# A decoder layer on eight cores: the mixer projection read out between two score tiles, fewer filler matmuls at the end, last experts weighed in pairs

## Chip, cores and metric

The kernel runs on the 8 cores of one Trainium2 chip. Every core computes the output rows of 64 of the 512 tokens; the cores do not exchange data. The metric is the device time of the slowest core in microseconds (us). Before the change it is 323.61 us, the median of three runs (323.46 to 324.28).

## The reference, cut to what matters

One decoder layer, float32, sequence 512, width 1024:

```
proj  = h @ w_in                         # q, six k/v parts, gates, z
k_cmp, v_cmp = compress(kc, pe, w1, w2)  # gelu(blocks @ w1) @ w2, 31 blocks of 32 tokens
o_cmp, o_slc, o_win = nsa_attention(...) # softmax(q k + bias) v over blocks, selected, window
mix   = concat(gated sum of the three, pool_mixer(z)) @ w_out
h     = layer_norm(ALPHA * h + mix)
q     = h @ wq                           # PEER: 8 heads, 2 sides
top 16 of each side -> top 16 of the 256 sums -> 16 expert rows per token and head
act   = gelu(h . u[expert])              # one dot product per expert
ffn   = sum over 128 experts of gate * act * v[expert]
out   = layer_norm(ALPHA * h + ffn)
```

pool_mixer averages z over causal windows of 2, 4, 8 and 16 tokens, subtracts z, and multiplies with one 128x128 matrix per group. "The mixer projection" below is the product of the pooled rows with z's part of w_in.

## The kernel before, in words

Each engine has its own program, written in order by hand; semaphores tie the programs together. Nothing is reordered by a planner.

**Head.** TensorE (PE) begins with `KEEP_WARM_FIRST` filler matmuls on zeros (L968), which compute nothing. Then come the projections of keys and values, in eight chunks of the width. Each chunk arrives by a DMA on SyncE's (SP's) queue; ScalarE (ACT) writes the high float16 half of it (`chunk_high`, L395 and L396), VectorE (DVE) the low half (`chunk_low`, L556), and PE multiplies three times (`three`, L949 to L951). After chunk 0 PE builds the line of position biases (`bias_line`, L962), which needs the one-hot table loaded on ACT's queue; DVE copies the line to memory on the chip after its second `chunk_low` (L570, L571), ACT sends it out by DMA after its third `chunk_high` (L403), and reads it back, skewed, as the bias tiles (L410). Those are first used by DVE's `scores(0)` (L600).

**Middle.** There are eight score tiles (step 0 to 7). For each PE multiplies (`scores`, L1041), DVE adds the bias and takes the maximum (`scores`, L600), ACT takes the exponential, DVE scales the rows (`rescale`, L608 to L615, a pair of steps at a time), PE transposes in four parts (`transposes`, L1064), and ACT (even steps) or DVE (odd steps) copies the result out of PSUM (`copy_pT`, L448 and L646). PE computes the mixer projection (L1105) between steps 5 and 6. DVE copies it out (`z_evac`, L668), PE transposes it (L1116), DVE copies that to yT (L671). `compress(0)` and `compress(1)` (L1016, 64 matmul records each) compute the hidden layer of the block compression, for keys and for values. They reuse the PSUM banks 7 and 6 of the mixer projection and its transposes, and so must come after the two copies. `hidden_rows` (L652) and `hidden_columns` (L1022) turn the hidden layer round. Then follow the mixer's group matrices (L1130), the compressed keys and values, the attention outputs, the output projection (L1156) in four pairs of weights, the first normalization, and the queries of the expert search (L1201).

**Gathers.** DVE finds the experts of each head group (`top_pairs`), four groups of 16. GpSimd (POOL) starts an indirect DMA per expert (L920), which brings 128 rows of u and v of 8 KB each into one of 12 slots; a slot is used again once its v row has been added. DVE computes the dot products (`dots`, L803), four at a time (`BATCH`), then ACT applies gelu (L515), DVE multiplies with the gates (L814), and ACT writes a diagonal matrix per expert (L522), with which PE adds the weighted v rows to one PSUM bank (`add_row`, L1244, four matmul records per expert). Every second expert is added on DVE instead (L825), but of the last eight experts none. The last four experts have their u rows fetched first (L938), then their v rows, the very last in two halves (L933).

**Tail.** In the last group PE runs fillers (`warm`, L956) behind its experts from the fourth on: 5 after each of experts 4, 6, 8, 9 and 10, and 14 after expert 11. Experts 12 to 15 follow. Then come statistics (L688), the second normalization (L859, L862) and the output DMA (L384).

## Time and profile before

| | |
|---|---|
| median of three runs | 323.61 us |
| the profiled execution, in all | 327.22 us |
| its span, slowest core (core 1) | 325.4 us |
| spans of the eight cores | 318.9, 325.4, 316.0, 321.1, 317.3, 318.4, 315.7, 321.7 us |
| PE, DVE, ACT, POOL busy on core 1 | 58%, 61%, 20%, 30% |
| bytes moved by DMA on core 1 | 96.35 MB, mean 296 GB/s |

Times in the trace count from the first instruction of a core. "PEclk" and "clock" are the granted TensorE clock as a share of 2.4 GHz: 1.00 is 2.4 GHz, 0.50 is 1.2 GHz. In a row of the timeline the bracket at the end says how long the engine had been idle before it, and what ended that.

### The profile page before, as it was taken

To read this page: it belongs to the slowest core of one execution; us is meant where nothing else is said; L and a number is where in the kernel's file an instruction comes from. 1 tells how busy PE (TensorE), PEld (TensorE's weight loads), DVE (VectorE), ACT (ScalarE), POOL (GpSimd) and SP (SyncE) were. 2 spreads that over 40 slices of the span, in tenths; PEclk is the share of its full clock that TensorE was granted. 3 is DMA by queue.
4 is the path that set the end of the run, shared out by engine and by line. 5 is a ranking of instruction groups with operands and counts; after the bars stand their busy time and mean duration, and the time that the engine had idled before them with its cause. 6 is when DMAs were issued, how large, how long until landed. Compare 5 with 4: busy or idle time off the path is not lost.

```text
span 325.4 us, 3312 instructions; the slowest of 8 cores (315.7 to 325.4 us)
## 1 busy us (share of the span) xinstructions
PE 187.8 (58%) x1055; PEld 88.9 (27%) x1055; DVE 197.0 (61%) x454; ACT 63.6 (20%) x161; POOL 97.6 (30%) x95
## 2 busy tenths in 40 slices
PE   7799999599989499240339340233440440444891
PEld 2244767398436255000004100000000000010230
DVE  2463706722133878888887788888764765764603
ACT  4344115513312302221101021100000000000310
POOL 0008941000000770432046621056414414581000
PEclk9789999879999956966557955575556556558598
DMA  8999979999970499999999999999999999999901
GB/s 196 322 321 292 314 194 283 324 341 333 346 283 2 150 294 322 341 346 342 344 341 341 345 338 343 303 348 338 339 342 344 345 334 342 344 335 309 369 13 32
DMA packets 17508, 96.35 MB, mean 296 GB/s; under 512 B 3880, under 2 KB 4137, under 8 KB 7124
## 3 DMA queue, kind: packets, MB, share of 16 engines
q0 software_dynamic: 9808, 67.11, 60.7%
q1 hardware_dynamic: 7030, 27.90, 26.7%
q10 hardware_dynamic: 654, 1.14, 1.5%
q8 instruction: 8, 0.13, 0.2%
q14 instruction: 8, 0.07, 0.1%
HBM read 95.61 MB, written 0.28 MB: 295 GB/s over the span
## 4 chain that ended last, share of the span: by engine, by line
PE 37%; DMA 26%; DVE 22%; issue 5%; POOL 3%; ACT 3%; DVEq 3%; ACTq 0%; POOLq 0%
DMA c<-in_uv,picks 23%; DVE c L803 9%; PE bank L1244 5%; DVE c L825 4%; PE bank L949 3%; PE bank L951 3%; PE bank L950 3%; PE bank L1201 3%; POOL c L920 3%; PE bank L1016 3%; DMA c<-in_onehot 3%; PE bank L1156 2%; PE bank L956 2%; PE bank L1041 1%; PE bank L1105 1%
## 5 line engine op out<-in xcount | busy, mean ns | idle before, releaser
L920 POOL DMA_INDIRECT ab<-in_uv,picks x40 | 44.8, 1121 | 123.4 <-DVE picks L744 55.9
L1244 PE MATMUL bank<-ab,c 128*64 128x512 f32 x96 | 37.2, 916 | 70.7 <-ACT c L522 70.7
L803 DVE CUSTOM_DVE_ANT_0 c<-ab,cmp_in 128x1024 f32<-128x1024 f32 x44 | 53.9, 1225 | 21.7 <-DMA ab<-in_uv,picks 14.5
L1244 PE MATMUL bank<-c 128*64 128x512 f32 x48 | 20.4, 983 | 43.5 <-ACT c L522 43.5
L1244 PEld LDWEIGHTS bank<-ab,c 128*64 128x64 f32 x96 | 8.0, 189 | 95.7 <-ACT c L522 83.2
L803 DVE CUSTOM_DVE_ANT_0 c<-c,cmp_in 128x1024 f32<-128x1024 f32 x20 | 24.5, 1225 | 11.7 <-DMA c<-in_uv,picks 8.5
L920 POOL DMA_INDIRECT c<-in_uv,picks x20 | 20.5, 1026 | 34.1 <-PE bank L1244 29.8
L515 ACT ACTIVATE picks<-picks 128x4 f32<-128x4 f32 x16 | 3.3, 206 | 121.4 <-DVEq L805 121.4
L825 DVE SCALAR_TENSOR_TENSOR c<-ab,picks,c 128x1024 f32<-128x1024 f32 x19 | 24.4, 1284 | 2.6 <-issue 0.5
L1244 PEld LDWEIGHTS bank<-c 128*64 128x64 f32 x48 | 4.0, 201 | 56.5 <-ACT c L522 50.6
L1201 PE MATMUL bank<-c,kT 128*64 128x256 f32 x128 | 18.5, 454 | 0.0
L949 PE MATMUL bank<-ab,c 128*128 128x512 f16 x32 | 13.2, 414 | 1.2 <-DVE ab L556 1.2
L688 DVE BATCH_NORM_STATS2 picks<-bank 128x6 f32<-128x256 f32 x4 | 1.5, 423 | 20.4 <-PE bank L1244 10.5
L1201 PEld LDWEIGHTS bank<-c,kT 128*64 128x64 f32 x128 | 10.8, 167 | 9.4 <-issue 6.6
L950 PE MATMUL bank<-ab,c 128*128 128x512 f16 x32 | 13.1, 410 | 0.0
L951 PE MATMUL bank<-ab,c 128*128 128x512 f16 x32 | 13.1, 410 | 0.0
L600 DVE CUSTOM_DVE_ANT_0 ab<-bank,bias 128x512 f32<-128x512 f32 x8 | 5.1, 689 | 12.2 <-PE bank L1041 12.2
L956 PE MATMUL bank<-pack_at 128*128 128x384 f16 x53 | 12.0, 370 | 0.0
L938 POOL DMA_INDIRECT ab<-in_uv,picks x7 | 9.4, 1349 | 8.0 <-PE bank L1244 6.3
L522 ACT ACTIVATE c<-pack_at,picks 128x64 f32<-128x64 f32 x36 | 10.3, 339 | 5.2 <-DVEq L816 5.2
L825 DVE SCALAR_TENSOR_TENSOR c<-c,picks 128x1024 f32<-128x1024 f32 x8 | 10.3, 1285 | 1.0
L1016 PE MATMUL bank<-c,cmp_in 128*64 128x128 f32 x128 | 9.7, 325 | 0.0
(194 smaller groups left out, 318.8 us busy)
## 6 DMA issues: line engine op xcount, KB each, us to landing
c<-in_units SPq DMA_DIRECT2D x20, 1024.0 KB, 19.2
ab<-in_first SPq DMA_DIRECT2D x8, 512.0 KB, 11.4
ab<-in_units SPq DMA_DIRECT2D x1, 1024.0 KB, 17.9
bias<-bias_line ACTq DMA_DIRECT2D x2, 512.0 KB, 19.0
ab<-in_uv,picks POOLq DMA_INDIRECT x49, 21.3
pack_bt<-in_pack_b SPq DMA_DIRECT2D x1, 466.0 KB, 14.1
own<-in_xown SPq DMA_DIRECT2D x1, 320.0 KB, 15.0
c<-in_uv,picks POOLq DMA_INDIRECT x20, 24.6
```

The source lines that it names most:

```text
L522: done = nc.scalar.activation(diag[:, n % DIAGS], eye2_t[:], ACTF.Copy, scale=weight[:, i, k:k + 1])
L803: nc.vector.tensor_tensor_reduce(out=junk, in0=slot(n)[:, 0], in1=h, scale=1.0, scalar=0.0, op0=ALU.mult, op1=ALU.add, accum_out=dot[:, i, ...
L825: nc.vector.scalar_tensor_tensor(out=acc, in0=slot(n)[:, 1], scalar=weight[:, i, k:k + 1], in1=acc, op0=ALU.mult, op1=ALU.add)
L920: pool.indirect_dma_start(out=slot(n).rearrange("p a d -> p (a d)"), out_offset=None, in_=uv, in_offset=bass.IndirectOffsetOnAxis(ap=first ...
L938: pool.indirect_dma_start(out=slot(n)[:, part], out_offset=None, in_=rows_of_4k, in_offset=bass.IndirectOffsetOnAxis(ap=at[:, k:k + 1], ax ...
L949: mm(ps, a[0], b[0], start=start, stop=False)
L950: mm(ps, a[0], b[1], start=False, stop=False)
L951: return mm(ps, a[1], b[0], start=False, stop=stop)
L956: mm(bank[into][:, 0:2 * A_GATES], warm_w, warm_x, start=True, stop=True)
L1016: done = mm(bank[HID_BANKS[kv]][rows(half), 0:P], cmp_in[:, kv, i], w[:, at:at + P], start=i == 0, stop=i == PAIRS_IN_BLOCK - 1)
L1201: done = mm(bank[PQ_BANKS[i % 2]][rows(half), 0:2 * P], hT[:, c], w[:, at:at + 2 * P], start=n == 0 and m == 0, stop=n == GROUP_UNITS - 1 ...
L1244: done = mm(bank[FFN_BANK][rows(half)], diag[:, (at - 1) % DIAGS], slot(n)[:, 1, cols], start=False, stop=(i, k) == LAST)
```

## The change

Four places of the programs change; what is computed does not.

1. Head: 13 fillers instead of 10; ACT does four `chunk_high` and DVE three `chunk_low` before the bias line is handled, one more each.
2. Middle, DVE: `rescale(1)`, then the mixer copy, come before the score tiles 6 and 7; the yT copy follows those; `rescale(2)` and `(3)` and `hidden_rows(0)` come before the first `copy_pT`. PE: after the scores 6 and 7 it transposes the mixer projection and runs `compress(0)`, then the transposes of steps 0 and 1, `hidden_columns(0)`, steps 2 and 3, `compress(1)`, steps 4 to 7. ACT: the Gelu table is loaded before `copy_pT(0)`, and `copy_pT(2)` moves behind the first hidden gelus.
3. Tail, fillers: 1 after each of experts 8, 9 and 10 instead of 5, and 6 after expert 11 instead of 14. Those behind experts 4 and 6 stay 5.
4. Tail, weights: in the last group experts 12 and 13 get their gelu, gate product and diagonals as soon as their two dot products are there, and 14 and 15 after theirs, in place of all four at once.

```diff
-KEEP_WARM_FIRST, KEEP_WARM = 10, (5, 4, 8, 2)
+KEEP_WARM_FIRST, KEEP_WARM = 13, (5, 4, 8, 2)
+    def batches(i):
+        return range(BATCHES + (i == HG - 1))
+    def span(i, b):
+        start = BATCH * b if b < BATCHES else LAST_PAIR
+        return start, LAST_PAIR if i == HG - 1 and b == BATCHES - 1 else min(start + BATCH, TOPK)
...
-        for c in range(3):
+        for c in range(4):
             chunk_high(c)
         act.wait_ge(frev_sb, 1)
...
         chunk_low(1)
+        chunk_low(2)
         dve.wait_ge(frev_ps, 1)
...
         rescale(0)
+        rescale(1)
+        dve.wait_ge(z_done, 1)
+        nc.vector.tensor_copy(z_rows, bank[Z_BANK][:, 0:2 * P]).then_inc(z_evac, 1)
         scores(6)
         scores(7)
-        rescale(1)
-        rescale(2)
-        rescale(3)
-        dve.wait_ge(z_done, 1)
-        nc.vector.tensor_copy(z_rows, bank[Z_BANK][:, 0:2 * P]).then_inc(z_evac, 1)
-        copy_pT(1)
         dve.wait_ge(zT_ps, 1)
...
+        rescale(2)
+        rescale(3)
+        hidden_rows(0)
+        copy_pT(1)
         copy_pT(3)
-        hidden_rows(0)
...
         scores(6)
         scores(7)
-        transposes(0)
-        transposes(1)
-        transposes(2)
-        transposes(3)
         pe.wait_ge(z_evac, 1)
...
         compress(0)
+        transposes(0)
+        transposes(1)
+        hidden_columns(0)
+        transposes(2)
+        transposes(3)
+        pe.wait_ge(zT_evac, 1)
+        compress(1)
         transposes(4)
         transposes(5)
-        hidden_columns(0)
-        pe.wait_ge(zT_evac, 1)
-        compress(1)
...
-                    warm(KEEP_WARM[0] if k < TOPK - 2 * BATCH else 5 if k < TOPK - BATCH - 1 else 14, LATE_WARM_BANK)
+                    warm(KEEP_WARM[0] if k < TOPK - 2 * BATCH else 1 if k < TOPK - BATCH - 1 else 6, LATE_WARM_BANK)
```

## Rows read from the trace of the kernel before

**Rows 1.** The view of the cores: span and mean granted clock.
```profile
core 1: 325.4 us, clock 0.738
core 2: 316.0 us, clock 0.762
core 7: 321.7 us, clock 0.749
```

**Rows 2.** Timeline of POOL, first gather of core 1, then of core 2.
```profile
106.25 1.15 POOL L920 DMA_INDIRECT ab<-in_uv,picks  x1 [55.94 <-DVE picks L744]
...
99.90 1.15 POOL L920 DMA_INDIRECT ab<-in_uv,picks  x1 [50.13 <-DVE picks L744]
```

**Rows 3.** Windows, core 1: stretch, engines' busy us, PEclk, DMA share, GB/s.
```profile
96.00:97.00 1.00, 0.74 (x5) 0.24 (x2) 0.88 (x4) 0.01 (x1) 0.00 (x0) 1.00 0.11 45
110.00:111.00 1.00, 0.00 (x0) 0.00 (x0) 0.88 (x4) 0.98 (x3) 0.73 (x2) 1.00 0.41 82
...
130.00:300.00 170.00, 57.67 (x168) 15.07 (x166) 125.91 (x245) 18.82 (x55) 65.89 (x57) 0.61 0.99 339
```

**Rows 4.** Timeline of PE, core 1, middle: start, us, line, idle before.
```profile
57.44 1.13 PE L1041 MATMUL bank<-kT,q_sb 64*128 64x512 f32 x4
...
60.95 1.10 PE L1064 MATMUL bank<-pack_at,ab 128*128 128x128 f32 x8 [1.36 <-DVE ab L615]
64.22 0.69 PE L1116 MATMUL bank<-pack_at,z_all 128*128 128x128 f32 x2 [2.18 <-DVE z_all L668]
64.84 6.01 PE L1016 MATMUL bank<-c,cmp_in 128*64 128x128 f32 x64
...
71.91 3.71 PE L1016 MATMUL bank<-c,cmp_in 128*64 128x128 f32 x64
...
76.59 1.00 PE L1130 MATMUL bank<-yT,pack_bt 128*128 128x64 f32 x8
```

**Rows 5.** Timeline of PE, core 2: the first compression.
```profile
59.12 5.38 PE L1016 MATMUL bank<-c,cmp_in 128*64 128x128 f32 x64
```

**Rows 6.** Timeline of DVE, core 1, middle.
```profile
49.36 0.69 DVE L600 CUSTOM_DVE_ANT_0 ab<-bank,bias 128x512 f32<-128x512 f32 x1 [8.36 <-PE bank L1041]
...
58.71 0.69 DVE L600 CUSTOM_DVE_ANT_0 ab<-bank,bias 128x512 f32<-128x512 f32 x1 [1.70 <-PE bank L1041]
...
62.48 0.16 DVE L608 RECIPROCAL picks<-picks 128x2 f32<-128x2 f32 x1
...
63.75 0.42 DVE L668 COPY z_all<-bank 128x256 f32<-128x256 f32 x1
```

**Rows 7.** The chain that ended last, core 1, tail: start, us, what.
```profile
302.60 1.98 PE bank L1244 x4
304.57 1.72 PE bank L956 x5
306.29 1.91 PE bank L1244 x4
308.19 1.09 PE bank L956 x5
...
312.22 2.38 PE bank L956 x14
314.60 3.61 PE bank L1244 x16
```

**Rows 8.** Windows, core 1: last bytes of DMA; a stretch of L1244 alone.
```profile
310.00:312.00 2.00, 2.00 (x11) 0.60 (x9) 0.00 (x0) 0.26 (x1) 0.00 (x0) 1.00 0.02 8
...
264.20:267.60 3.40, 2.82 (x8) 0.76 (x8) 3.05 (x3) 0.52 (x2) 0.07 (x1) 0.51 0.98 323
267.60:271.00 3.40, 0.47 (x3) 0.00 (x0) 1.98 (x4) 0.00 (x0) 2.86 (x3) 0.99 1.02 364
```

**Rows 9.** Timeline of ACT, core 1, tail: diagonals of the last four.
```profile
307.89 1.06 ACT L522 ACTIVATE c<-pack_at,picks 128x64 f32<-128x64 f32 x4 [0.32 <-DVEq L816]
```

**Rows 10.** Timeline of PE, head: core 7, then core 1.
```profile
1.18 4.45 PE L968 MATMUL bank<-kT 128*128 128x512 f16 x10 [1.18 <-DVE kT L565]
7.88 0.58 PE L949 MATMUL bank<-ab,c 128*128 128x512 f16 x1 [2.26 <-DVE ab L556]
...
13.09 1.25 PE L962 MATMUL bank<-c 33*8 33x288 f32 x4
...
11.26 1.84 PE L962 MATMUL bank<-c 33*8 33x288 f32 x4 [2.08 <-DMA c<-in_onehot]
```

More of the change, by code:

```diff
@@ L70 @@
 BATCHES = TOPK // BATCH
+LAST_PAIR = TOPK - BATCH // 2
 AB_SLOTS, SLOTS = 8, 12
@@ L288, in w_parts, with batch_of @@
         return [key_w[:, c, part, n * P:(n + 1) * P] for part in range(2)]
+    def batches(i):
[3 more added lines that the diff above has]
+        return start, LAST_PAIR if i == HG - 1 and b == BATCHES - 1 else min(start + BATCH, TOPK)
+    def batch_of(i, k):
+        return BATCHES if i == HG - 1 and k >= LAST_PAIR else k // BATCH
     def by_dve(i, k):
@@ L403, in _ @@
         act.dma_start(frev_d, frev).then_inc(frev_out, 16)
-        for c in range(3, KC - 1):
+        for c in range(4, KC - 1):
             chunk_high(c)
@@ L453, in _ @@
         v_out(1)
+        nc.scalar.activation(root_t[:], eps_t[:], ACTF.Gelu)
         copy_pT(0)
-        copy_pT(2)
-        nc.scalar.activation(root_t[:], eps_t[:], ACTF.Gelu)
         for kv in range(2):
@@ L466, in _ @@
             done.then_inc(hid_done, 1)
-            copy_pT(2 * kv + 4)
+            for s in (2, 4) if kv == 0 else (6,):
+                copy_pT(s)
         nc.scalar.activation(root_t[:], eps_t[:], ACTF.Exp)
@@ L512, in weights @@
         def weights(i, b):
-            four = slice(BATCH * b, BATCH * (b + 1))
-            act.wait_ge(dot_done, TOPK * i + BATCH * (b + 1))
+            four = slice(*span(i, b))
+            act.wait_ge(dot_done, TOPK * i + span(i, b)[1])
             nc.scalar.activation(gelu[:, i, four], dot[:, i, four], ACTF.Gelu).then_inc(gelu_done, 1)
             act.wait_ge(weight_done, BATCHES * i + b + 1)
-            for k in (k for k in range(BATCH * b, BATCH * (b + 1)) if not by_dve(i, k)):
+            for k in (k for k in range(*span(i, b)) if not by_dve(i, k)):
                 n = used(i, k)[1] - 1
@@ L538, in _ @@
         for i in range(HG):
-            for b in range(BATCHES):
+            for b in batches(i):
                 if b == BATCHES // 2 and i + 2 < HG:
@@ L571, in _ @@
         nc.vector.tensor_copy(frev[:, FREV // 2:], bank[7][0:HEADS, 0:FREV // 2]).then_inc(frev_sb, 1)
-        for c in range(2, KC):
+        for c in range(3, KC):
             chunk_low(c)
@@ L798, in dots @@
         def dots(i, b):
-            for k in range(BATCH * b, BATCH * (b + 1)):
+            for k in range(*span(i, b)):
                 n = TOPK * i + k
@@ L807, in weights @@
         def weights(i, b):
-            four = slice(BATCH * b, BATCH * (b + 1))
+            four = slice(*span(i, b))
             if b == 0:
@@ L818, in add_rows @@
         def add_rows(i, b):
-            for k in (k for k in range(BATCH * b, BATCH * (b + 1)) if by_dve(i, k)):
+            for k in (k for k in range(*span(i, b)) if by_dve(i, k)):
                 n = TOPK * i + k
@@ L843, in _ @@
         for i in range(HG):
-            for b in range(BATCHES):
+            for b in batches(i):
                 if b == BATCHES // 2 and i + 2 < HG:
@@ L1236, in add_row @@
             n = TOPK * i + k
-            pe.wait_ge(diag_done, BATCHES * i + k // BATCH + 1)
+            pe.wait_ge(diag_done, BATCHES * i + batch_of(i, k) + 1)
             if (i, k) != LAST:
```

## The prediction

> **What bounds the kernel now.** I read the view of the cores first [rows 1]. Core 1 is the slowest at 325.4 us, core 2 takes 316.0. Nearly ten microseconds lie between cores that run one program, so something early or late differs, and the reader should ask where. The first gather answers most of it [rows 2]: core 1 starts it at 106.25 us, core 2 at 99.90, 6.35 apart. From that start to the end of the span it is 219.1 us on core 1 and 216.1 on core 2. So the span is a front of 100 to 106 us and a rest that is about the same wherever it starts.
>
> The windows say why the rest is so stiff [rows 3]: from 130 to 300 us the DMA engines are busy 0.99 of the time at 339 GB/s, while PE is busy 58 of 170 us. The gathers are bound by bytes. Ahead of them DMA has almost nothing to do: in 96 to 97 us its share has fallen to 0.11, the weights being there, and at 110 to 111 it is 0.41 and rising. A front that ends earlier therefore starts the gathers earlier by as much, with some 14 us of empty DMA to close on core 1. This gives the rule for the sum: what the front saves on its chain arrives at the end in full, what is saved between 115 and 300 us arrives nowhere, and what is saved after the last bytes land (DMA share 0.02 from 310 us on [rows 8]) arrives again.
>
> In the front the chain of waits is nearly all PE. So I looked in PE's timeline for brackets with idle time, and found the largest ones around 60 us [rows 4]. In the tail the chain is PE without a gap from 302.60 to 318.21 us [rows 7], and part of that are fillers.
>
> **Middle, what it costs now.** On core 1 the scores of steps 6 and 7 begin at 57.44 and the group matrices of the mixer at 76.59: 19.15 us [rows 4]. In it PE is idle 1.36 us for the rescaled rows of step 2 and 2.18 us for the mixer copy. DVE does that copy last, at 63.75, after three rescales [rows 6], though its input is ready at 57.4. A third cost hangs on these two. The first compression takes 6.01 us, the second, the same 64 records, 3.71 [rows 4]: the first ran mostly at 1.2 GHz, after PE had stood idle, the second at 2.4. That is 2.3 us. On core 2 the first takes 5.38 [rows 5], so there it is 1.7.
>
> **Middle, after.** DVE is free at 57.01, since it was idle 1.70 us before 58.71. rescale(1), whose exponentials are long done, costs 1.27 (62.48 to 63.75), so the mixer copy starts at 58.28 and ends at 58.70 [rows 6]. It fits into DVE's idle time: scores(6) starts at about 58.8 as now. PE ends its scores at about 58.50, waits 0.25, transposes the mixer (0.4 at full clock), and starts compress(0) at about 59.4 in place of 64.84. From there I lay the pieces end to end at full clock: compress(0) 3.65 to 63.1; steps 0 and 1 1.05, hidden column 0.2, steps 2 and 3 1.05 to 65.4; compress(1) 3.65 to 69.1; steps 4 to 7 2.1 to 71.2; the second hidden column must wait for DVE, which copies step 5 and then the hidden rows, to about 71.3; the group matrices at 71.4. Against 76.59 that is 5.2 us. What could be late next: the two remaining rescales end on DVE at about 63.2, compress(0) at 63.1, and the first rows of steps 0 and 1 are ready before; hidden_rows(0) ends at 63.6, needed at 64.2; yT's copy is done at 60.6, needed at 65.4. ACT loads its table in the shadow of compress(0) and must have copied step 0 by 69.1; it has done so by about 64.5. All these have half a microsecond or more. Weights are no limit, as DMA is through by 96 and PE waited for none of them. Where the clock cost is the 1.7 of core 2 the gain is some 0.6 less or, if the low stretch there partly lay elsewhere, 4.3. If the clock cost did not go at all, 2.9. I take 5.0.
>
> SP's queue passes the same waits sooner: the sub keys and wq(1) wait for the mixer's transpose, wq(2) and wq(3) for compress(1). The loads are issued some 5 us earlier into a queue that is full anyway, so the last weight lands as before, at about 96. I cost this at nothing; if it pushed a weight that PE needs, the cover would be the 14 us of empty DMA.
>
> **Tail, fillers.** The rows give two prices of a filler: 1.72/5 = 0.34 us at low clock and 2.38/14 = 0.17 at full; and of an expert: 1.91 to 1.98 low, 3.61/4 = 0.90 full [rows 7]. After expert 8 four fillers go (1.72 becomes 0.34, 1.38 saved), after 9 four (1.09 becomes 0.34, 0.75), after 10 four (0.68), after 11 eight (1.36): 4.2 us. Against this stands the clock. The group of 1.09 behind expert 9 is dearer than 5 x 0.17 = 0.86, so its first 0.46 us were still at 1.2 GHz: the clock came back at about 308.6. Without the fillers expert 10 begins at 302.60 + 1.97 + 0.34 + 1.91 + 0.34 = 307.16, and until 308.6 it runs at half speed: 1.4 us, 0.7 lost. Net 3.5 us. PE would then reach expert 12 at about 311.1 and be through at 314.7 in place of 318.21. Do the data allow it? The last bytes land before 311 [rows 8], the last expert is due at 313.8. Diagonals are ready at 308.95 [rows 9]. PE stays the bound. At most the data would allow some 3 us more.
>
> **Tail, pairs.** Splitting the last four adds one gelu, one gate product and the waits between (the bracket of rows 9 shows 0.32 of such waiting, and the same again falls on DVE). Dots 14 and 15 move back by about 0.6 us, and the last diagonals to 309 or 309.6. PE needs the first of them at 311.0 either way, so this part is worth nothing here, and costs nothing. Its bounds are 0.6 lost, and 0.6 gained if PE ever got there first.
>
> **Head.** On core 7 the ten fillers end at 5.5, PE is idle 2.26 us, and its first real matmul starts at 7.88 in a stretch at 1.2 GHz. The twelve matmuls of chunk 0 last to 13.09 [rows 10], 0.43 us apiece. At full clock (0.215 apiece, as the other half of the price) they would take 2.6. Three more fillers carry PE to about 6.7 us at low clock and cut the idle time to 1.2. If this brings the clock up before 7.9 it is worth up to 2.6 us on that core; if not, nothing. Where chunk 0 is early, at 6.4, fillers that run past that cost at most 0.3. Core 1's trouble is another: PE waits for the one-hot table until 11.26, and the fillers do nothing for it. I take 0.8 for the slowest core, between 0 and 2.6 and nearer to nothing, since only part of the cores are in core 7's position. The extra chunk ahead of the bias line delays the line by one low half and one high half, 0.7 us or so. The bias tiles have slack: DVE's first scores waited for PE, not for them [rows 6]. Zero, at worst 1.
>
> **The sum.** For the profiled execution, 327.22 us in all with a span of 325.4: 5.2 + 3.5 off core 1 is 318.5. That execution is 3.6 us over the median, and core 1's late table is why. Core 7, with 321.7 + 1.8 around it = 323.5, stands where the median of 323.61 is. From the median: 323.6 - 5.0 - 3.5 - 0.8 = 314.3. With the ends of each term: 323.6 - 4.3 - 3.0 = 316.3 and 323.6 - 5.2 - 3.8 - 2.6 = 312.0.
>
> **Rivals.**
>
> (A) As summed, 312 to 316.5. Chance 0.74.
>
> (B) The clock falls in the middle all the same. Steps 0 to 7 are now transposed in two runs of 2.1 to 2.4 us each, and the low clock that compress(0) met on core 1 came after PE had done little but 1.10 us of transposes and idle time [rows 4]. If it is the transposes that don't hold the clock, a low stretch of the present kind comes back between 63 and 72 us and costs what it costs now, 1.7 to 2.3, or twice that with one behind each run: 316.0 to 318.2. For it: the fall did follow transposes. Against: it followed idle time just as well, and the steps 4 to 7 of now, beside the compressions, ran at full clock. Chance 0.09. The Trainium skill, TensorE: Matmul & The Clock Gate, Part 4 (PE-mode transpose), speaks for B: a transpose does not count as PE activity in the way that a matmul does. By that rule the forecast is about 317, without it 314.3; the rows here can't tell the two apart.
>
> (C) The fillers were what brought the clock back at 308.6, and the fp32 matmuls of the experts alone don't. Then experts 8 to 15 all run at 1.91: 15.3, with nine fillers 3.1, from 302.60 to 321.0, 2.8 later than now in place of 3.5 sooner: 320.6. Against it stand two stretches [rows 8]: in 264.2 to 267.6 PE did nothing but L1244, busy 2.82 of 3.40 us at 0.51, and in the next stretch the clock is 0.99. Chance 0.05.
>
> (D) The front's gain is lost in the gathers: they start earlier and land no earlier. For it, only that DMA is the bound; against it, cores 1 and 2 differ by 6.35 us in their start and hold 219.1 and 216.1 from there, so an earlier start has been an earlier end. 323.6 - 3.5 = 320.1, the head's part being lost too. Chance 0.06.
>
> (E) Slower. The new order of the middle is a chain of small pieces at low clock: once the clock falls at about 59 us it does not come back before the queries, as in the gather stage, where the mean is 0.61 [rows 3]. 27 us of front work at half speed cost 13.5: 323.6 - 9.3 + 13.5 = 327.8. It decides from 18.6 us of low clock on, where the added 9.3 eats all of the gain. Against it: in the front PE is nearly always busy, in the gather stage a third of the time. Chance 0.04.
>
> The remaining 0.02 are cases between.
>
> **From these to the numbers.** The likeliest case gives 314.3. A range from 311.9 to 318.2 holds A, B and some of what lies beyond; C, D and E are left out above it. A measurement of this kernel tells about 0.3% (1 us) from no change. Faster by more than that: A to D, 0.94. Within: 0.02. Slower: E and some room for what I don't see, 0.04.
>
> **What would show it.** Middle: PE's idle bracket before L1116 falls from 2.18 to about 0.25, that before L1064 disappears, compress(0) takes 3.7 us on every core, and from the start of L1041 at step 6 to L1130 it is 14.0 us. Each core's first gather is then 4.3 to 5.2 us earlier, relative to its L1105. B shows as L1016 or L1064 at twice their duration with PEclk 0.5 between 60 and 72 us. Tail: PE without a gap from expert 8 on, and 12.1 us from there to the end of L1244 instead of 15.6; C shows as the last x16 group of L1244 taking 7.6 us. Pairs: the last dot product 0.6 us later behind the one of expert 13 than now, and no idle bracket of PE behind the diagonals. Head: on cores with a late chunk 0, L949 spaced by 0.21 us instead of 0.43. D shows as gathers that start earlier and the same time of the last landing. The prediction is wrong in its main step if the gap from the first gather to the span's end grows by more than it shrank in the tail.

## The result and the profile after

The changed kernel took 313.78 us (median of 4 runs, 313.10 to 314.61); the kernel before took 323.94 beside it (323.46 to 324.54). The ratio is 0.9686 with an interval of 0.9655 to 0.9718. Forecast were 314.3 and a range of 311.9 to 318.2. The total is met to 0.5 us, the terms behind it less well: the middle is worth up to 1 us more than I took, the head probably about 1 us more, the tail in this execution about 1 us less. The experiments sort that out. A few executions of the experiments, 1.5% or more over the fastest of the same kernel and most of them with one die at a lower granted clock, are left out of all times and ratios below.

The view of the cores comes first again: span and mean granted clock, changed kernel.

```profile
core 5: 311.7 us, clock 0.736
core 6: 308.6 us, clock 0.749
```

Before, 9.7 us lay between the fastest and the slowest core [rows 1]; now it is 3.1. Core 1, which was last with 325.4, takes 311.0. The slowest is now core 5, and its execution took 313.46 us in all.

The first gather on POOL, core 5 and then core 1, changed kernel (start, duration, line, idle time before and what ended it):

```profile
95.96 1.15 POOL L934 DMA_INDIRECT ab<-in_uv,picks  x1 [45.79 <-DVE picks L758]
...
94.96 1.15 POOL L934 DMA_INDIRECT ab<-in_uv,picks  x1 [45.01 <-DVE picks L758]
```

In [rows 2] these stood at 106.25 and 99.90. All eight cores now start between 94.8 and 96.2. From the slowest core before to the slowest after, the span shrank by 13.8 us: 10.3 up to the first gather (106.25 to 95.96), and the other 3.5 from there to the last expert's end (211.9 to 208.4). By the times the gain is 10.2 us, since the profiled execution of before was 3.6 over its median, as the prediction noted.

Now the middle. Timeline of PE, core 5, changed kernel (start, us, line, tiles, count):

```profile
53.17 1.13 PE L1055 MATMUL bank<-kT,q_sb 64*128 64x512 f32 x4
54.40 0.44 PE L1126 MATMUL bank<-pack_at,z_all 128*128 128x128 f32 x2
54.77 3.71 PE L1030 MATMUL bank<-c,cmp_in 128*64 128x128 f32 x64
58.41 1.09 PE L1078 MATMUL bank<-pack_at,ab 128*128 128x128 f32 x8
59.34 0.27 PE L1036 MATMUL bank<-pack_at,q_rows 128*128 128x128 f32 x1
59.45 1.04 PE L1078 MATMUL bank<-pack_at,ab 128*128 128x128 f32 x8
60.42 3.71 PE L1030 MATMUL bank<-c,cmp_in 128*64 128x128 f32 x64
64.06 1.97 PE L1078 MATMUL bank<-pack_at,ab 128*128 128x128 f32 x16
66.14 0.33 PE L1036 MATMUL bank<-pack_at,q_rows 128*128 128x128 f32 x1
66.30 1.01 PE L1144 MATMUL bank<-yT,pack_bt 128*128 128x64 f32 x8
```

Set it beside [rows 4]. There is no bracket with idle time left. Both compressions take 3.71 us, where the first took 6.01. From the start of the scores of steps 6 and 7 to the group matrices it is 66.30 - 53.17 = 13.13 us against 19.15. DVE, same core, shows why PE need not wait:

```profile
53.93 0.42 DVE L678 COPY z_all<-bank 128x256 f32<-128x256 f32 x1
54.44 0.69 DVE L614 CUSTOM_DVE_ANT_0 ab<-bank,bias 128x512 f32<-128x512 f32 x1
```

The mixer copy ends at 54.35, PE's scores at 54.30, and the next instruction of PE starts at 54.40. Windows over this stretch and over the gathers, core 5 (stretch, sum; PE, PEld, DVE, ACT, POOL busy; PEclk, DMA share, GB/s):

```profile
52.00:58.00 6.00, 5.90 (x90) 4.73 (x88) 5.44 (x19) 2.81 (x6) 0.00 (x0) 1.00 0.97 294
58.00:64.00 6.00, 6.00 (x91) 5.55 (x87) 2.21 (x5) 2.38 (x7) 0.00 (x0) 1.00 0.99 323
64.00:70.00 6.00, 5.89 (x59) 5.13 (x55) 1.99 (x4) 3.48 (x9) 0.00 (x0) 1.00 1.00 329
...
130.00:290.00 160.00, 54.27 (x156) 13.93 (x156) 118.17 (x232) 16.71 (x51) 62.21 (x54) 0.58 0.99 338
```

The granted clock is 1.00 through the middle. The gathers still run at a DMA share of 0.99 and 338 GB/s, as in [rows 3]: the front's gain arrives at the end because the stiff stretch was moved, not changed.

The tail: the chain that ended last, core 5, changed kernel; PE's timeline of the last fillers and experts on core 0; and the row of core 5's own timeline that compares with it:

```profile
291.52 1.97 PE bank L1258 x4
293.50 0.43 PE bank L970
...
298.70 1.29 PE bank L970 x6
299.99 4.38 PE bank L1258 x16
```

```profile
298.68 1.15 PE L970 MATMUL bank<-pack_at 128*128 128x384 f16 x6
299.76 3.65 PE L1258 MATMUL bank<-ab,c 128*64 128x512 f32 x16
...
299.92 4.43 PE L1258 MATMUL bank<-ab,c 128*64 128x512 f32 x16
```

Expert 8 to the end takes 304.37 - 291.52 = 12.85 us against 15.6 in [rows 7]. But the sixteen records of the last four experts take 4.43 us in the timeline here (4.38 in the chain, which leaves out overlaps) and 3.65 on core 0. The windows say why (core 5 and core 0, same columns as above):

```profile
296.00:302.00 6.00, 6.00 (x23) 1.70 (x25) 2.42 (x5) 2.24 (x5) 0.00 (x0) 0.81 0.54 202
```

```profile
297.00:304.00 7.00, 6.41 (x31) 1.86 (x27) 0.69 (x3) 2.07 (x4) 0.00 (x0) 1.00 0.24 96
```

Core 5 has a granted clock of 0.81 in its tail, a value that no core shows anywhere in the profile of before. It comes back below.

### The profile page after: what moved, and what is told of

Read it like the earlier page. It is cut to its first block, busy times and chain, and to the rows that moved or that the text cites. A ratio compares the mean times of both kernels' runs of the same rounds, so it can differ in the third digit from the quotient of the medians.

```text
span 311.7 us, 3282 instructions; the slowest of 8 cores (308.6 to 311.7 us)
## 1 busy us (share of the span) xinstructions
PE 175.8 (56%) x1038; PEld 82.7 (27%) x1038; DVE 196.2 (63%) x455; ACT 64.4 (21%) x162; POOL 98.7 (32%) x95
## 3 DMA queue, kind: packets, MB, share of 16 engines
q10 hardware_dynamic: 654, 1.14, 1.8%
## 4 chain that ended last, share of the span: by engine, by line
PE 31%; DVE 28%; DMA 26%; issue 6%; POOL 3%; DVEq 3%; ACT 2%; POOLq 0%
DMA c<-in_uv,picks 24%; DVE c L817 11%; PE bank L1258 5%; DVE c L839 4%; PE bank L963 4%; PE bank L964 3%; PE bank L965 3%; POOL c L934 3%; PE bank L1030 2%; PE bank L1170 2%; DMA ab<-in_first 2%; PE bank L1215 1%; PE bank L1085 1%; PE bank L1018 1%; PE bank L1055 1%
## 5 line engine op out<-in xcount | busy, mean ns | idle before, releaser
L1258 PE MATMUL bank<-ab,c 128*64 128x512 f32 x96 | 39.1, 961 | 73.1 <-ACT c L535 73.1
L1258 PE MATMUL bank<-c 128*64 128x512 f32 x48 | 21.1, 1011 | 43.8 <-ACT c L535 43.8
L934 POOL DMA_INDIRECT c<-in_uv,picks x20 | 21.4, 1068 | 34.6 <-PE bank L1258 30.2
L528 ACT ACTIVATE picks<-picks 128x4 f32<-128x4 f32 (+1 forms) x17 | 3.5, 206 | 127.2 <-DVEq L819 127.2
L1215 PE MATMUL bank<-c,kT 128*64 128x256 f32 x128 | 14.6, 381 | 0.0
L963 PE MATMUL bank<-ab,c 128*128 128x512 f16 x32 | 12.1, 380 | 1.5 <-DVE ab L569 1.5
L965 PE MATMUL bank<-ab,c 128*128 128x512 f16 x32 | 12.1, 379 | 0.0
L964 PE MATMUL bank<-ab,c 128*128 128x512 f16 x32 | 12.1, 379 | 0.0
L569 DVE SCALAR_TENSOR_TENSOR c<-ab,c 128x512 f16<-128x512 f32 x8 | 5.5, 692 | 9.3 <-ACT c L409 9.3
L839 DVE SCALAR_TENSOR_TENSOR c<-c,picks 128x1024 f32<-128x1024 f32 x8 | 10.3, 1284 | 1.0
L1215 PEld LDWEIGHTS bank<-c,kT 128*64 128x64 f32 x128 | 9.0, 138 | 6.3 <-issue 2.2
L963 PE MATMUL bank<-c,ab 128*128 128x256 f16 x32 | 8.8, 273 | 0.0
```

The costliest lines, as they stand in the source:

```text
L839: nc.vector.scalar_tensor_tensor(out=acc, in0=slot(n)[:, 1], scalar=weight[:, i, k:k + 1], in1=acc, op0=ALU.mult, op1=ALU.add)
L934: pool.indirect_dma_start(out=slot(n).rearrange("p a d -> p (a d)"), out_offset=None, in_=uv, in_offset=bass.IndirectOffsetOnAxis(ap=first ...
L963: mm(ps, a[0], b[0], start=start, stop=False)
L964: mm(ps, a[0], b[1], start=False, stop=False)
L965: return mm(ps, a[1], b[0], start=False, stop=stop)
L1215: done = mm(bank[PQ_BANKS[i % 2]][rows(half), 0:2 * P], hT[:, c], w[:, at:at + 2 * P], start=n == 0 and m == 0, stop=n == GROUP_UNITS - 1 ...
```

## What the cores show side by side

One number per kernel hides that the program runs on eight cores, so I took the same distances on each core of each profile. Values are us, the lowest and highest of the eight cores or their median.

| kernel | z's end to group matrices | compress(0) | first gather starts | gather to last landing | expert 8 to end | last landing to PE's end |
|---|---|---|---|---|---|---|
| before | 18.2 (six cores), 19.0, 19.1 | 5.3 to 6.0 | 99.9 to 106.3 | median 203.7 | median 15.26 | median 5.9 |
| changed | 13.07 | 3.72 | 94.8 to 96.2 | 205.0 | 12.65 | 3.0 |
| changed, again | 13.1 | 3.72 | 94.7 to 96.2 | 205.1 | 11.66 | 2.55 |

"z's end" is the end of the mixer's projection (L1105 before, L1119 after), which begins a stretch that is the same on every core.

## The experiments

All times are medians of runs on the same chip as the runs of before that they are compared with. The kernel before had 325.9, 325.0 and 324.8 us on the chips of the three sets. A gain in us is worked out from the ratio, which is not the quotient of the two medians; the difference of the medians can be up to 0.8 us off it. And a measurement repeats less well than its interval says: of the three kernels measured in two sets one came out the same within 0.23%, the other two moved by 0.60 and 0.75%, some 2 us.

### One part alone

Three kernels take one part of the change each. In the first, only the order of the middle:

```diff
         rescale(0)
+        rescale(1)
+        dve.wait_ge(z_done, 1)
+        nc.vector.tensor_copy(z_rows, bank[Z_BANK][:, 0:2 * P]).then_inc(z_evac, 1)
         scores(6)
         scores(7)
...
-        transposes(0)
-        transposes(1)
-        transposes(2)
-        transposes(3)
         pe.wait_ge(z_evac, 1)
...
         compress(0)
+        transposes(0)
+        transposes(1)
+        hidden_columns(0)
+        transposes(2)
+        transposes(3)
+        pe.wait_ge(zT_evac, 1)
+        compress(1)
```

with ACT's new order of copies.

> The kernel before with the middle part alone (mixer copy between the score tiles, compressions ahead of the transposes). Theory 1, the prediction's: on each core 5.1 to 6.0 us go between the end of the mixer projection and the mixer's group matrices (the changed kernel took 13.1 us there, before 18.2 to 19.1), and all of it arrives at the end: 318.0 to 319.2 us against 323.9, ratio 0.982 to 0.985. Theory 2, the gathers take back what the front gives, since they then begin while the last weights still land: at least 1.5 of the 5 to 6 us are lost, 319.7 to 321 us, and the time from the first gather to the last dot product is 1.5 us longer than before. Theory 3, the front's gain is lost altogether: 323.9.

Measured: 319.36 us, ratio 0.9812 (0.9758 to 0.9865), so 6.1 us (4.4 to 7.9). PE, core 5 of this kernel: the end of the projection that begins the stretch, and its end.

```profile
51.48 3.71 PE L1118 MATMUL bank<-c,ab 128*64 128x128 f32 x64
...
68.25 1.01 PE L1143 MATMUL bank<-yT,pack_bt 128*128 128x64 f32 x8
```

The distance from z's end to the group matrices is 13.06 us here and within 0.01 of it on all eight cores, and compress(0) takes 3.71 or 3.72. The whole of the middle's gain is in this order, and it does not need any other part.

The second has only the fillers of the tail:

```diff
-                    warm(KEEP_WARM[0] if k < TOPK - 2 * BATCH else 5 if k < TOPK - BATCH - 1 else 14, LATE_WARM_BANK)
+                    warm(KEEP_WARM[0] if k < TOPK - 2 * BATCH else 1 if k < TOPK - BATCH - 1 else 6, LATE_WARM_BANK)
```

> The kernel before with the fewer fillers of the tail alone. Theory 1, the prediction's: PE from expert 8 to the end of expert 15 takes 12.1 us on a core that had 15.6, and 3.0 to 3.7 us go on every core: 320.2 to 320.9 us against 323.9, ratio 0.989 to 0.991. Theory 2, the clock comes back later without the fillers: the last sixteen records take up to 7.6 us instead of 3.6, and the time is 324 to 326.7. Theory 3, something between: the clock comes back but at the level of 0.81 that four cores of the changed kernel showed in the tail, which takes 1 us of the gain: 321.3.

Measured: 322.32 us, ratio 0.9867 (0.9815 to 0.9919), 4.3 us; the medians lie 3.6 apart. PE, core 5 of this kernel, tail:

```profile
303.93 1.98 PE L1244 MATMUL bank<-c 128*64 128x512 f32 x4 [6.67 <-ACT c L522]
305.84 0.50 PE L956 MATMUL bank<-pack_at 128*128 128x384 f16 x1
306.27 1.98 PE L1244 MATMUL bank<-c 128*64 128x512 f32 x4
...
308.61 1.12 PE L1244 MATMUL bank<-c 128*64 128x512 f32 x4
...
312.02 3.65 PE L1244 MATMUL bank<-ab,c 128*64 128x512 f32 x16
```

Here is the prediction's sum in rows: expert 10 starts 4.68 us behind expert 8 (I had 4.56), and the end comes at 315.67, 11.74 us behind it (I had 12.1). The median over the cores is 11.85 against 15.26, 3.4 us.

The third has only the head:

```diff
-KEEP_WARM_FIRST, KEEP_WARM = 10, (5, 4, 8, 2)
+KEEP_WARM_FIRST, KEEP_WARM = 13, (5, 4, 8, 2)
...
-        for c in range(3):
+        for c in range(4):
             chunk_high(c)
...
+        chunk_low(2)
         dve.wait_ge(frev_ps, 1)
```

> The kernel before with the head part alone (13 fillers first, one chunk more ahead of the bias line). Theory 1: the three fillers bring the clock up before the first real matmul on cores whose chunk 0 is late, so no core ends the bias line later than 12 us (before: 10.25 to 14.34), and the time falls by 1.5 to 2.6 us: 321.3 to 322.4, ratio 0.992 to 0.995. Theory 2: the early bias lines of the changed kernel's profile were luck of the arrivals, and the head is worth nothing that can be measured: 323.4 to 324.4. Under theory 2 some core still has L949 spaced by 0.43 us in chunk 0.

Measured: 323.99 us, ratio 0.9944 (0.9909 to 0.9980), 1.8 us, where the forecast had 0.8. The interval is 0.7 to 3.0 us, so this time alone does not exclude the forecast.

The three gains add up to 1.88 + 1.33 + 0.56 = 3.77% and the whole change brought 3.14 to 3.37%. With intervals of about half a per cent on each of the two larger parts that is no contradiction.

### The last four weighed in one batch

The changed kernel, without its pairs:

```diff
     def batches(i):
-        return range(BATCHES + (i == HG - 1))
+        return range(BATCHES)
...
     def batch_of(i, k):
-        return BATCHES if i == HG - 1 and k >= LAST_PAIR else k // BATCH
+        return k // BATCH
```

> The changed kernel with the last four experts weighed together again. Theory 1, the prediction's: PE reaches expert 12 about 2 us after its weight is there in either version, so the pairs are worth nothing: 313.3 to 314.3 us, ratio to the kernel before 0.967 to 0.970. Theory 2: the pairs cost, as the last dot product is 0.6 us later: 313.2. Theory 3: with the fewer fillers PE does get there first, and the pairs win 0.5 to 1.0 us: 314.3 to 314.8, with an idle bracket of PE ahead of the last sixteen records.

Measured: 314.64 us, ratio 0.9647 (0.9584 to 0.9709). The changed kernel has 0.9686 and, measured again, 0.9663; the intervals overlap. The pairs are worth nothing that this can tell, and its interval is 2 us wide to either side. The traces say more. Without pairs, as with them, no core has idle time ahead of the last sixteen records: PE comes to the diagonals after they are ready. The pairs move the last two dot products by some 0.5 us: from the start of the one of expert 13 to that of 14 it is 1.99 us on core 5 of the changed kernel and 1.46 on core 2 without pairs; I had 0.6.

### Is it the transposes that let the clock fall?

The changed kernel transposes steps 0 to 3 ahead of the second compression and steps 4 to 7 behind it. Here all eight come ahead of it, in one run:

```diff
-        pe.wait_ge(zT_evac, 1)
-        compress(1)
         transposes(4)
...
         transposes(7)
+        pe.wait_ge(zT_evac, 1)
+        compress(1)
```

> The changed kernel with PE's transposes of steps 4 to 7 ahead of compress(1), so that steps 0 to 7 and one hidden column are transposed in one run of some 4 us with no other matmul in it. Theory 1: transposes hold the clock as other matmuls do; the granted clock stays 1.00 from the head to 99 us, compress(1) takes 3.7 us, and from the end of the mixer projection to the group matrices it is 13.1 to 13.7 us (the second hidden column now waits 0.4 for its rows): 313.8 to 314.5 us, ratio 0.969 to 0.971. Theory 2, rival B of the prediction and the rule that transposes don't count as activity of PE: the clock falls to 0.50 in or behind the run, compress(1) takes 5.4 to 6.4 us on most cores, and the time is 315.5 to 316.5.

Measured: 316.23 us, ratio 0.9737 (0.9696 to 0.9778), and the same kernel again, in the third set,

> The changed kernel with eight transposes of steps in one run, once more, because its 316.2 us were 1.7 more than its profile explains (the middle 13.20 us on every core in place of 13.07, the clock at 1.00 throughout). Theory 1: that was the chip and the spread of arrivals; beside the changed kernel it is within 0.5 us of it. Theory 2: the order costs 1 us or more in a way that the profiled execution didn't show; it is 0.4% or more behind the changed kernel again.

314.26 us, ratio 0.9662 (0.9625 to 0.9698). So in time the second does not differ from the changed kernel and the first was about 2 us off, which the repeat did not bear out. What decides is the trace. PE, core 5, and the window over it:

```profile
59.04 1.09 PE L1078 MATMUL bank<-pack_at,ab 128*128 128x128 f32 x8
...
60.08 2.78 PE L1078 MATMUL bank<-pack_at,ab 128*128 128x128 f32 x24
62.80 3.71 PE L1030 MATMUL bank<-c,cmp_in 128*64 128x128 f32 x64
66.90 0.33 PE L1036 MATMUL bank<-pack_at,q_rows 128*128 128x128 f32 x1 [0.39 <-DVE q_rows L666]
```

```profile
59.00:64.00 5.00, 5.00 (x58) 4.79 (x57) 2.53 (x5) 2.62 (x8) 0.00 (x0) 1.00 1.03 328
```

For 3.8 us PE does nothing but transposes and the one hidden column, then a compression at 3.71 us: full clock, on all eight cores of both profiles. Rival B is refuted for fp32 transposes of this kind in runs of up to 3.8 us, when PE is busy without a gap, and with it the rule that stood beside it and by which the forecast would have been about 317. A longer run was not tried. The one cost of this order is a bracket of 0.39 us before the second hidden column, and z's end to the group matrices is 13.20 instead of 13.06.

### What did the idle time cost by itself?

The gain of the middle has two parts, idle time and clock, and the change removes both at once. This kernel is the one before with PE's idle brackets of [rows 4] filled by work that computes nothing:

```diff
         transposes(1)
+        warm(6, ZT_BANK)
         transposes(2)
         transposes(3)
+        warm(11, ZT_BANK)
         pe.wait_ge(z_evac, 1)
```

> The kernel before, with 6 fillers ahead of the transposes of step 2 and 11 ahead of the mixer's transposes, that is in the two idle stretches of 1.36 and 2.18 us in the middle; no order is changed. It parts the idle time from its effect on the clock. Theory 1: the low clock of 59 to 69 us is caused by the idle time; with fillers compress(0) takes 3.7 us on every core and the middle 16.5 us in place of 18.2 to 19.1 (as on the one core of the run with fewer tail fillers where the clock happened not to fall), and the time falls by 1.7 to 2.5 us: ratio 0.992 to 0.995. Theory 2: the clock falls for another reason and the fillers change nothing, or cost up to 0.3 us.

Measured: 323.17 us, ratio 0.9935 (0.9903 to 0.9967), 2.1 us. PE, core 7:

```profile
57.29 1.14 PE L956 MATMUL bank<-pack_at 128*128 128x384 f16 x6
...
59.74 1.95 PE L956 MATMUL bank<-pack_at 128*128 128x384 f16 x11
62.08 0.44 PE L1118 MATMUL bank<-pack_at,z_all 128*128 128x128 f32 x2 [0.39 <-DVE z_all L668]
62.45 3.71 PE L1016 MATMUL bank<-c,cmp_in 128*64 128x128 f32 x64
...
71.91 1.00 PE L1132 MATMUL bank<-yT,pack_bt 128*128 128x64 f32 x8
```

The copy comes no sooner, but compress(0) takes 3.71 us: filling the idle time alone keeps the clock, with the transposes where they were. From z's end to the group matrices it is 16.53 to 16.55 us on all eight cores. So of the 5.1 us that the middle saves on six cores, 18.2 to 16.54 is clock (1.66 us) and 16.54 to 13.06 is idle time (3.48 us); where compress(0) took 6.0 the clock part is 2.5. The prediction had 1.7 to 2.3 for the clock and, if it did not go at all, 2.9 for the rest. The kernel with only the tail's edit has one core where the clock happened not to fall without any filler: compress(0) 3.71 and again 16.54.

### Ten fillers or thirteen

The changed kernel, with the old count:

```diff
-KEEP_WARM_FIRST, KEEP_WARM = 13, (5, 4, 8, 2)
+KEEP_WARM_FIRST, KEEP_WARM = 10, (5, 4, 8, 2)
```

> The changed kernel with 10 fillers first instead of 13; the new order of the chunks and the bias line stays. Theory 1: the three fillers are what the head part is worth; some cores end the bias line at 12.5 to 14.3 us again (with 13 fillers: 10.2 to 12.0 on all of 24 cores seen), and the time is 1.5 to 2.3 us above that of the changed kernel: 315.3 to 316.1, ratio 0.974 to 0.976. Theory 2: the order is what it is worth: 313.8, ratio 0.969, with the bias lines of all cores below 12 us.

Measured: 316.21 us, ratio 0.9723 (0.9686 to 0.9761), 1.2 to 1.9 us over the changed kernel (0.9686 and 0.9663). This time by itself settles little, as the changed kernel was not measured in the same set and two other kernels moved by more between sets. The traces do: the extra chunk ahead of the bias line is still in this kernel, and the late bias lines are back, so it is the three fillers that take them away. Head of PE, core 7 of the changed kernel, then core 2 of this one:

```profile
1.18 4.26 PE L982 MATMUL bank<-kT 128*128 128x512 f16 x13 [1.18 <-DVE kT L578]
7.92 0.38 PE L963 MATMUL bank<-ab,c 128*128 128x512 f16 x1 [2.47 <-DVE ab L569]
...
10.60 1.13 PE L976 MATMUL bank<-c 33*8 33x288 f32 x4
```

```profile
1.18 4.45 PE L982 MATMUL bank<-kT 128*128 128x512 f16 x10 [1.18 <-DVE kT L578]
7.99 0.58 PE L963 MATMUL bank<-ab,c 128*128 128x512 f16 x1 [2.37 <-DVE ab L569]
...
13.20 1.24 PE L976 MATMUL bank<-c 33*8 33x288 f32 x4
```

Both cores get chunk 0 late, at 7.9 us, and on both PE is idle for some 2.4 us ahead of it. Yet the first real matmul takes 0.38 us on the one and 0.58 on the other, and the bias line comes 2.6 us earlier. The fillers' own rows differ: ten in 4.45 us are 0.445 apiece, all at low clock; thirteen in 4.26 cannot be, as they would need 5.8, so the clock rose within them.

All profiles together tell how common this is. At full clock the twelve matmuls of chunk 0 take 2.75 us. With ten fillers they took 4.1 to 5.3 us on 22 of 40 cores. On 11 of the 22 the records show no full clock before 9.8 us; on the other 11 it was there by 5.6 us at the latest, and fell again before chunk 0 was through. Seven of the 22 had got their chunk early, before 6.9 us. With thirteen fillers the full clock was there by 7.2 us on all of 72 cores, within the fillers on more than half of them, and the twelve took over 3.1 us on two, where it had fallen again. The idle time ahead of chunk 0 is shorter as well: in three profiles with ten fillers (before, idle brackets filled, this one) and three with thirteen (changed, its repeat, no tail fillers), each kind has twelve cores whose first real matmul starts after 7.4 us; it is 2.2 us in the median with ten and 1.4 with thirteen. How much of the gain comes from which of the two was not separated.

What comes of it: with ten fillers the bias line ends later than 12.1 us on 23 of 40 cores, with thirteen on 2 of 72 (two more lie at 12.0 and 12.1). And in the profiles with the new middle, the latest first gather of any core is at 97.92 and 98.95 us with ten (two profiles), at 95.95 to 98.19 with thirteen (eight profiles, median 96.48). So by the traces the three fillers are worth about 2 us to the slowest core. They do not help a core that waits for the one-hot table: one with thirteen (no tail fillers and one last batch, core 7) waited 1.63 us for it, lost the clock behind that, and started its gathers at 98.2.

### Without any fillers in the tail

The changed kernel, with

```diff
-                    warm(KEEP_WARM[0] if k < TOPK - 2 * BATCH else 1 if k < TOPK - BATCH - 1 else 6, LATE_WARM_BANK)
+                    warm(KEEP_WARM[0] if k < TOPK - 2 * BATCH else 0 if k < TOPK - BATCH - 1 else 0, LATE_WARM_BANK)
```

> The changed kernel without any filler behind experts 8 to 11. Theory 1: PE is still the bound there and the experts' matmuls alone bring the clock back; nine fillers of 0.17 to 0.34 us go, 1.5 to 2.2 us, less where the last bytes (1.1 to 4.1 us ahead of PE's end now) leave no room: 312.0 to 312.8 us, ratio 0.963 to 0.966. Theory 2: without them the clock comes back later or not at all, the last sixteen records take 5 to 7.6 us: 314 to 316. Theory 3: the data are now the bound, with an idle bracket of PE ahead of the last record groups, and less than 0.7 us is won.

Measured: 312.60 us, ratio 0.9608 (0.9574 to 0.9642). PE, core 3, tail:

```profile
295.08 5.06 PE L1258 MATMUL bank<-c 128*64 128x512 f32 x16 [7.39 <-ACT c L535]
300.51 1.08 PE L1258 MATMUL bank<-ab,c 128*64 128x512 f32 x4 [0.37 <-DMA ab<-in_uv,picks]
...
303.03 2.26 PE L1258 MATMUL bank<-ab,c 128*64 128x512 f32 x8 [0.17 <-DMA ab<-in_uv,picks]
```

The experts' own fp32 matmuls bring the clock back, with no filler at all between them: 16 records in 5.06 us, a mean of 0.32 against the 0.49 of low clock, and then 0.27 each. On the other cores the sixteen take 5.1 to 6.4 us. The idle brackets are now ended by DMA on six of the eight cores: PE waits for bytes. On every core it ends 1.12 us behind the last landing. This was measured again beside the changed kernel, and with the last four in one batch:

> The changed kernel without any filler behind experts 8 to 11, once more and beside the changed kernel. Theory 1: in every profiled core PE ended 1.12 us behind the last bytes in place of 1.5 to 4.1 (median 3.0), so 1.5 to 2.2 us are won for good: ratio to the changed kernel 0.993 to 0.995, ratio to the kernel before 0.961 to 0.965. Theory 2: the lower time was the spread of arrivals, and the two differ by less than 0.3%.

> The changed kernel unaltered, as the reference for the three others on this chip: ratio 0.967 to 0.970, some 1 us more or less in us than its first 313.8. If the gain depends on the chip (the ratios of parts came from another one), the ratio is 0.964 or below, or 0.972 or above.

> The version without fillers, and with the last four experts weighed together: it takes from the pairs the cover that PE's fillers gave. Theory 1: PE now reaches expert 12 before or as its weight is there, and the pairs are worth 0.2 to 1.0 us here, seen as an idle bracket of PE before the last sixteen records that ACT's diagonals end, and PE's end more than 1.12 us behind the last bytes. Theory 2: the last bytes still come after the last weights by more than 1 us, PE ends 1.12 us behind them in this version too, and the pairs are worth nothing even without fillers.

| kernel | time | ratio | interval | last landing to PE's end |
|---|---|---|---|---|
| no tail fillers | 312.60 | 0.9608 | 0.9574 to 0.9642 | 1.12 on every core |
| no tail fillers, again | 313.98 | 0.9668 | 0.9634 to 0.9701 | 1.12 on every core |
| changed | 313.78 | 0.9686 | 0.9655 to 0.9718 | 1.5 to 4.1 |
| changed, again | 313.79 | 0.9663 | 0.9626 to 0.9701 | 1.4 to 2.9 |
| no tail fillers, one batch of four | 314.22 | 0.9685 | 0.9638 to 0.9731 | 1.14 to 1.67 |

The trace says that dropping the fillers saves another 1.4 to 1.9 us between the last landing and the end (medians of 2.55 and 3.0 down to 1.12). The time does not say it: one measurement shows a gain of 0.8%, the next none. The two that ran side by side in the third set differ by 0.2 us. A better kernel than the changed one is not established. One candidate is the metric: the slowest core decides, and its last bytes land at different times from execution to execution. In the two profiles of the changed kernel the latest landing of any core was 301.6 and 302.8, so this alone moves by 1.2 us; without tail fillers it was 304.2 and 302.7. Why stays open.

With the four weighed in one batch there is a visible cost at last. PE and ACT, core 1, no tail fillers and one batch:

```profile
292.42 5.79 PE L1258 MATMUL bank<-c 128*64 128x512 f32 x16 [6.22 <-ACT c L535]
299.40 3.65 PE L1258 MATMUL bank<-ab,c 128*64 128x512 f32 x16 [1.19 <-ACT c L535]
```

```profile
298.29 1.06 ACT L535 ACTIVATE c<-pack_at,picks 128x64 f32<-128x64 f32 x4 [0.32 <-DVEq L830]
```

PE waits 1.19 us for the diagonals, and all four experts follow them. That is the "0.6 gained if PE ever got there first" of the prediction, but it comes to 0.5 us at most behind the last landing (1.67 for 1.12), median 0.1.

## Point by point

**What bounds the kernel: right.** "What the front saves arrives at the end in full" was the rule for the sum, and rival D its denial. From the first gather to the last landing it is 205.0 us (median) in the changed kernel, which starts at 95. It is 205.0 with only the tail's edit (starts from 98.2 to 106.5) and 205.4 with the idle brackets filled (98.1 to 101.6). An earlier start is an earlier landing by the same amount, and D is refuted. One caution: the profiled execution of before has 203.7, lower than all the others. Taken alone against the changed kernel it would suggest that 1.3 us of the front were given back; three kernels with the old order of the middle (205.0, 205.3 and 205.4) say that they were not.

**Middle, 5.0 taken: right mechanism, undersized.** 14.0 us were forecast from the scores of step 6 to the group matrices and 13.13 measured; a gain of 5.1 on six cores, 6.0 on the two where the clock cost was larger, 6.1 in the time of the kernel with this part alone. Most of the 0.9 is in three pieces. compress(0) starts 1.60 behind the start of the scores (53.17 to 54.77), where I had 57.44 to 59.4, 1.96. The first two groups of eight transposes take 0.93 and 0.97 from start to start, not 1.05 each. And the first hidden column takes 0.11, not 0.2. The split into idle and clock, of which the forecast said "if the clock cost did not go at all, 2.9", measured 3.48 and 1.66.

**The queue of weights: right.** The cores' start of gathers follows the front's end by the same 29.66 us from the group matrices in both kernels. Nothing that PE needs came later.

**Tail, 3.5 taken: right, and partly hidden.** With this edit alone it is 3.4 on the traces, and on the time 4.3 by the ratio (2.6 to 6.0 by the interval) and 3.6 by the medians. In the profile of the changed kernel it is 15.26 to 12.65, 2.6 us: on four of its cores (2 to 5) the clock is 0.81 in the tail, and the sixteen last records take 4.43 instead of 3.65, 0.78 us. The repeat's profile, with none at 0.81 there, has 11.66, 3.6 us. Rival C is refuted by the kernel without fillers: the clock comes back without them. That PE stays the bound there with the new count was right as well; of the "some 3 us more" that the data would at most allow, the kernel without fillers finds 1.9 (PE ends 1.12 behind the bytes instead of 3.0).

**Pairs, nothing taken: right.** Kept or dropped, the time is the same within the interval, and PE waits for no diagonal either way.

**Head, 0.8 taken: too small as far as the runs tell, and this is the step that failed.** The head measured 1.8 us, with an interval that still holds 0.8 at its edge; the first gathers of the slowest cores give about 2. Two things in the step were wrong. I took core 7's gain of up to 2.6, saw it on "only part of the cores", and weighed it by that share. But the time is that of the slowest core, and whichever core is late in its bias line is likely to be it: a gain on the late cores counts until another core becomes the slowest. And I took the gain to belong to cores whose chunk 0 is late. With ten fillers the low clock met chunk 0 on 15 of 20 late cores, but also on 7 of 20 early ones, where I had the fillers cost "at most 0.3". The mechanism that I gave, fillers that carry PE further towards chunk 0 (to 6.7 us, idle time 1.2), is there, with a median of 1.4. Beside it, thirteen fillers had the clock up by 7.2 us on every core, and with ten it was not up before 9.8 us on 11 of 40. The two of 72 cores that lost it again (bias line to 13.31 us both) say that the cure is not complete. What decides when the clock rises within the group is open; the count was not varied further.

**Rival E: refuted.** Granted clock 1.00 from 52 to 70 us on core 5, and both compressions at 3.71 or 3.72 on all eight.

**The sum.** 314.3 came out within 0.5 us, though the head was about 1 us too small and the middle 0.1 to 1 too small. That is in part luck. In the profiled execution some of it was spent where the prediction had nothing, as four cores at 0.81 in the tail cost 0.8; but the repeat's profile has no such tail and the same time, so this is not shown to be what made the total fit. The terms measured one by one add up to more than the whole, within their intervals. A total that is right does not prove its terms.

## A clock of 0.81

I had not expected a third level. It is on no core of the kernel before, nor of the kernels with only the head's edit, only the tail's, or ten first fillers. It is in the changed kernel on cores 2 to 5, in several stretches from 166 us on and over the tail; no other profile has it in the tail. In other profiles a pair of neighbouring cores shows it: 2 and 3 with the middle alone and in the repeat of the changed kernel; 2 and 3 without tail fillers and with one last batch; 4 and 5 without pairs, without tail fillers (but none in its repeat), and with the idle brackets filled; 0 and 1 with the transposes in a row, and in the repeat of that one all four of the die. The window of core 2 in the repeat of the changed kernel (columns as before):

```profile
93.00:104.00 11.00, 7.38 (x70) 5.09 (x68) 8.99 (x43) 3.32 (x7) 5.84 (x6) 0.81 0.85 288
```

Its price where PE is the bound is in the tail of core 5 above: 4.43 us for what takes 3.65 on core 0, a ratio of 0.82. At the end of the front, where other profiles have it, it costs 0.1 us at most (up to 29.78 from the group matrices to the first gather instead of 29.66). Where DMA is the bound it costs little or nothing: from the first gather to the last landing the cores with it have 204.9 to 205.7 us, the others 204.7 to 205.4. What brings it on is open. The changed kernel's cores end their fronts within 1.5 us of each other, so their dense stretches lie side by side, but one kernel with an old front (idle brackets filled) has it too.

The Trainium skill, TensorE: Matmul & The Clock Gate, Part 1, describes a peak-current limit that takes a whole die to 13/16 of full clock once three of its cores run dense matmuls. The value agrees with the trace (0.81). The reach agrees in one profile (cores 0 to 3); in the others, two of a die's four cores have it.

## What to carry to other kernels

- Price a stretch of a busy engine in two parts, idle time and the clock behind it, and look at both: idle brackets of 1.36 and 2.18 us in front of a dense run cost 1.7 to 2.5 us again behind them. Moving one short copy ahead of longer work on another engine, and the work that needed it forward on PE, removed both.
- In a kernel on many cores whose time is that of the slowest, don't weigh a gain by the share of cores that get it. Ask whether they are the late ones: then it counts in full until another core is the slowest.
- When fillers keep an engine's clock up ahead of dense work, ask whether the work itself would do it. Here sixteen of the experts' own matmul records did, and fewer fillers saved 3.4 us where PE was the bound; when the last of them went, the bytes were the bound, and a further gain was not established.
